# mLSTM layer: denominators from sums kept as rows instead of columns, context scores first

**Profiler page.** The page is one execution under the profiler, slowest core; times in us unless marked ns, Lnnn a source line. Parts: engine busy times, 40 slices in busy tenths (PEclk is TensorE's granted clock), DMA queues, the critical chain, the costliest instruction groups (busy, mean ns, idle before and its releaser), DMA issues.

```text
span 2675.7 us, 39086 instructions
## 1 busy us (share of the span) xinstructions
PE 2524.6 (94%) x16497; PEld 2190.1 (82%) x16497; DVE 1205.5 (45%) x1878; ACT 860.3 (32%) x1690; POOL 1379.7 (52%) x791
## 2 busy tenths in 40 slices
PE   7999998889999997989999999999999998999987
PEld 6986666879999996988987987997897898866667
DVE  3155555446666668524323322422425314455553
ACT  3134443135455447113311321321322102254431
POOL 3544444636666666562645545545545454445542
PEclk8999998899999998989999999989989999999998
DMA  7342210325555552330212211212211332310001
GB/s 260 95 135 83 83 58 16 111 82 171 168 163 165 169 148 76 103 104 33 89 48 79 74 55 64 96 44 68 89 48 48 118 119 52 95 29 20 27 25 62
DMA packets 297025, 238.90 MB, mean 89 GB/s; under 512 B 61150, under 2 KB 280864, under 8 KB 295828
## 3 DMA queue, kind: packets, MB, share of 16 engines
q1 hardware_dynamic: 290784, 205.10, 25.7%
q10 hardware_dynamic: 2404, 21.22, 2.0%
q0 software_dynamic: 3664, 10.09, 1.1%
HBM read 212.28 MB, written 24.09 MB: 88 GB/s over the span
## 4 chain that ended last, share of the span: by engine, by line
PE 88%; DVE 6%; ACT 3%; POOL 1%; DMA 1%; issue 1%; ACTq 0%; SPq 0%; DVEq 0%; POOLq 0%
PE ps L255 12%; PE ps L259 12%; PE ps L258 12%; PE ps L248 5%; PE ps L250 4%; PE ps L249 4%; PE ps L1599 4%; PE ps L1602 4%; PE ps L1603 4%; PE ps L1189 4%; PE ps L1253 3%; PE ps L2690 3%; PE ps L1235 3%; PE ps L1700 2%; PE ps L452 2%; PE ps L1133 2%
## 5 line engine op out<-in xcount | busy, mean ns | idle before, releaser
L274 POOL TENSOR_TENSOR w_hi<-ring,ones 128x1024 fp32r<-128x1024 f32 x212 | 412.8, 1947 | 619.3 <-DMA ring<-in_mla_w_in_dram 124.2
L275 POOL TENSOR_TENSOR w_lo<-ring,w_hi 128x1024 fp32r<-128x1024 f32 x212 | 519.6, 2451 | 16.7
L255 PE MATMUL ps<-h_hi,w_hi 128*128 128x320 f32 x1248 | 401.2, 321 | 25.5 <-DVE yT_r L2101 11.3
L259 PE MATMUL ps<-h_hi,w_lo 128*128 128x320 f32 x1248 | 390.3, 313 | 0.0
L258 PE MATMUL ps<-h_lo,w_hi 128*128 128x320 f32 x992 | 309.1, 312 | 0.0
L1398 POOL TENSOR_TENSOR room<-room 128x640 f32<-128x640 f32 (+1 forms) x148 | 164.7, 1149 | 240.4 <-DVE room L1338 240.4
L255 PEld LDWEIGHTS ps<-h_hi,w_hi 128*128 128x128 f32 x1248 | 238.6, 191 | 35.6 <-issue 10.7
L258 PE MATMUL ps<-yT_r,w_hi 128*128 128x320 f32 x768 | 240.2, 313 | 0.0
L259 PEld LDWEIGHTS ps<-h_hi,w_lo 128*128 128x128 f32 x1248 | 238.4, 191 | 0.0
L1599 PE MATMUL ps<-h_hi,w_hi 128*128 128x320 f32 x736 | 235.2, 320 | 3.0 <-DVE room L2005 3.0
L1603 PE MATMUL ps<-h_hi,w_lo 128*128 128x320 f32 x736 | 227.5, 309 | 0.0
(11 more groups left out here) (394 smaller groups left out, 5582.5 us busy)
## 6 DMA issues: line engine op xcount, KB each, us to landing
yT<-in_ada_w_dram SPq DMA_DIRECT2D x28, 1024.0 KB, 7.3
ring<-in_ssd_w_in_dram SPq DMA_DIRECT2D x48, 512.0 KB, 6.4
ring<-in_ml_w_in_dram SPq DMA_DIRECT2D x48, 512.0 KB, 4.4
room<-acs_rows SPq DMA_DIRECT2D x80, 256.0 KB, 4.9
ring<-in_mla_w_in_dram SPq DMA_DIRECT2D x24, 512.0 KB, 4.8
hT<-in_ada_w_dram SPq DMA_DIRECT2D x12, 1024.0 KB, 5.0
room<-in_ada_w_dram SPq DMA_DIRECT2D x8, 1024.0 KB, 12.2
ring<-in_mla_w_out_dram SPq DMA_DIRECT2D x16, 512.0 KB, 4.3
```

Of the source, the lines that this page charges most:

```text
L255: mm = pe.matmul(wide(b)[:, c], hi, x_hi[:, c], start=start, stop=False)
L259: mm = pe.matmul(wide(b)[:, c], lo, x_hi[:, c], start=False, stop=stop)
L274: pool_t.after(pool.tensor_tensor(hi, raw, one.broadcast_to(raw.shape), ALU.mult))
L275: pool.tensor_tensor(lo, raw, hi.bitcast(F32), ALU.subtract).then_inc(w_split, 1)
```

**Starting point.**

| | value |
|---|---|
| time, median of 3 (range) | 2688.64 us (2674.21 to 2689.13) |
| profiled execution, its own time | 2677.39 us |
| its span | 2675.7 us |
| TensorE (PE) busy | 2524.6 us, 94% |
| weight loads (PEld) busy, beside PE | 2190.1 us, 82% |
| GpSimd / VectorE / ScalarE busy | 1379.7 / 1205.5 / 860.3 us |
| PE's share of the chain that ended last | 88% |
| mean granted TensorE clock | 0.963 of full |

**Task.**

```python
def mlstm_scan(q, k, v, ig, lf, c0, n0, m0):
...
        wmat = jnp.exp(dmat - m_i[..., None]).astype(qc.dtype)
        g_inter = jnp.exp(m_inter - m_i)
        s = jnp.einsum('bihk,bjhk->bhij', qc, kc) * wmat
        num = (jnp.einsum('bhij,bjhv->bihv', s, vc).astype(F32)
               + g_inter.swapaxes(1, 2)[..., None] * jnp.einsum('bihk,bhkv->bihv', qc, cs).astype(F32))
        den = jnp.sum(s, axis=-1).astype(F32) + g_inter * jnp.einsum('bihk,bhk->bhi', qc, ns).astype(F32)
        denom = jnp.maximum(jnp.abs(den), jnp.exp(-m_i))
        hc = (num / denom.swapaxes(1, 2)[..., None]).astype(qc.dtype)
...
```

**Patch.** The sums are made as rows. Two columns standing in the array, one of ones beside one of zeros (`m_sel`), take the sums of the weighted scores while the scores move, forward sums to row 32 and backward sums to row 33 of bank 3; four normaliser columns stand while 512 columns of queries move, to rows 0 to 3. ScalarE copies both groups of rows to `m_srow` (two new copies per head), TensorE turns them to the columns of bank 3 that VectorE reads as before. Ones still move against the two context tiles. The context block of the scores comes first of the five, in TensorE's order, in ScalarE's weights and in VectorE's products. The pieces of the sums stand between the same tiles of the output gate, and the last of them now comes before tile 4 and not behind it. One semaphore is dropped (`m_lf_ready`; `m_gates_read` counts to 2 in its place), and GpSimd sets the three columns of `m_sel`.

```diff
...
@@ -2290,11 +2290,14 @@
+        m_srow = k_flat[:, 4 * DH:5 * DH]
+        SUMS, QN = slice(32, 34), slice(0, 4)
         k_ctx = [(ada_rows[:, 0:P], ada_rows[:, P:2 * P], tri[:, 0], tri[:, 1])[k] for k in range(KH)]
         gate_w = tri[:, 0].rearrange("p (k n) -> p k n", n=16)
 
         R_BC, R_G, R_M, R_GI, R_EN, R_WE = 0, 2, 4, 6, 12, 14
 
+        SCORE_ORDER = (LC, 0, 1, 2, 3)
...
@@ -2497,6 +2500,8 @@
+            for n, v in enumerate((0.0, 1.0, 0.0)):
+                pool.memset(m_sel[:, n:n + 1], v).then_inc(masks_made, 1)
...
@@ -2621,8 +2626,8 @@
-                for j in range(NT):
-                    if j == 0:
+                for j in SCORE_ORDER:
+                    if j == SCORE_ORDER[0]:
...
@@ -2650,22 +2655,41 @@
-            def sums(h, tokens_of):
-                if tokens_of[0] == 0:
-                    pe.wait_ge(S["m_sw_ready"], NT * h + NT)
-                    if h == 0:
-                        pe.wait_ge(S["m_n_high"], 2)
-                for i in tokens_of:
-                    at = 8 * i
-                    for d, a, j, st, sp_ in blocks(i):
-                        mm = pe.matmul(bank(3)[:, at + d:at + d + 1], a, ones[:, 0:1], start=st, stop=sp_)
-                    for k in range(KH if i < LC else 0):
-                        n0 = n0_both[:, KH * h + k:KH * h + k + 49:16]
-                        pe.matmul(bank(3)[:, at + 2:at + 6], q_hi[:, k, i * P:(i + 1) * P], n0, start=(k == 0), stop=False)
-                        mm = pe.matmul(bank(3)[:, at + 2:at + 6], q_lo[:, k, RAW_LAT + i * P:RAW_LAT + (i + 1) * P], n0,
-                                       start=False, stop=(k == KH - 1))
-                if tokens_of[-1] == NT - 1:
-                    mm.then_inc(S["m_den_done"], 1)
+            def memory_rows(h):
+
+                pe.wait_ge(S["m_sw_ready"], NT * h + 1)
+                if h == 0:
+                    pe.wait_ge(S["m_n_high"], 2)
+                for k in range(KH):
+                    n0 = n0_both[:, KH * h + k:KH * h + k + 49:16]
+                    pe.matmul(bank(3)[QN, 0:LAT], n0, q_hi[:, k, 0:LAT], start=(k == 0), stop=False)
+                    mm = pe.matmul(bank(3)[QN, 0:LAT], n0, q_lo[:, k, RAW_LAT:RAW_LAT + LAT], start=False, stop=(k == KH - 1))
+                mm.then_inc(S["m_sums_done"], 1)
+
+            def sum_rows(h, js):
+                for j in js:
+                    pe.wait_ge(S["m_sw_ready"], NT * h + j + 2)
+                    if h == 0 and j == 0:
+                        pe.wait_ge(masks_made, MASKS + 5)
+                    pe.matmul(bank(3)[SUMS, j * P:LAT], m_sel[:, 1:3], m_sw[:, j, 0:LAT - j * P], start=(j == 0), stop=False)
+                    mm = pe.matmul(bank(3)[SUMS, 0:(j + 1) * P], m_sel[:, 0:2], m_sw[:, j, LAT - j * P:TOK], start=False,
+                                   stop=(j == LC - 1))
+                if js[-1] == LC - 1:
+                    mm.then_inc(S["m_sums_done"], 1)
+
+            def sum_columns(h):
+                pe.wait_ge(S["m_srow_copied"], 2 * h + 2)
+                for i in range(LC):
+                    c = slice(i * P, (i + 1) * P)
+                    mm = pe.transpose(bank(3)[:, 8 * i + 2:8 * i + 6], m_srow[QN, c], ident[QN, QN])
+                mm.then_inc(S["m_sums_done"], 1)
+                pe.wait_ge(S["m_sums_done"], 4 * h + 3)
+                for i in range(LC):
+                    c = slice(i * P, (i + 1) * P)
+                    mm = pe.transpose(bank(3)[:, 8 * i:8 * i + 2], m_srow[SUMS, c], ident[SUMS, SUMS])
+                for d, a, _, st, sp_ in blocks(LC):
+                    mm = pe.matmul(bank(3)[:, 8 * LC + d:8 * LC + d + 1], a, ones[:, 0:1], start=st, stop=sp_)
+                mm.then_inc(S["m_sums_done"], 1)
...
@@ -2708,13 +2732,13 @@
-                sums(h, (0,))
+                memory_rows(h)
+                sum_rows(h, (0, 1))
                 tile(h, "o", 2)
-                sums(h, (1,))
+                sum_rows(h, (2, 3))
                 tile(h, "o", 3)
-                sums(h, (2,))
+                sum_columns(h)
                 tile(h, "o", 4)
-                sums(h, (3, 4))
...
@@ -2884,6 +2908,11 @@
+
+            def copy_row(h, n):
+                act.wait_ge(S["m_sums_done"], 4 * h + n + 1)
+                r = (QN, SUMS)[n]
+                act.activation(m_srow[r], bank(3)[r, 0:LAT], ACT.Copy).then_inc(S["m_srow_copied"], 1)
...
@@ -2957,8 +2986,13 @@
-                for i in range(NT):
-                    read_o(h, i)
+                read_o(h, 0)
+                read_o(h, 1)
+                copy_row(h, 0)
+                read_o(h, 2)
+                copy_row(h, 1)
+                read_o(h, 3)
+                read_o(h, 4)
...
@@ -3022,9 +3056,10 @@
-            def weighted(h, j):
-                dve.wait_ge(S["m_s_done"], NT * h + j + 1)
-                dve.wait_ge(S["m_w_ready"], NT * h + j + 1)
+            def weighted(h, n):
+                dve.wait_ge(S["m_s_done"], NT * h + n + 1)
+                dve.wait_ge(S["m_w_ready"], NT * h + n + 1)
+                j = SCORE_ORDER[n]
...
@@ -3037,7 +3072,7 @@
-                dve.wait_ge(S["m_den_done"], h + 1)
+                dve.wait_ge(S["m_sums_done"], 4 * h + 4)
...
```

More of the change, by code:

```diff
@@ L2284, in hybrid_flow_step @@
         m_stat, m_mv, m_sd = c_(NT, 6), c_(NT, 2), c_(NT)
-        m_m0, m_new = c_(2), c_(2)
+        m_m0, m_new, m_sel = c_(2), c_(2), c_(3)
         m_kw = m_row.rearrange("p a b -> p (a b)")[:, 0:2 * DH].rearrange("p (d n) -> p d n", d=2)
@@ L2333, in hybrid_flow_step @@
         y3_hi += [wide_r[:, 8 + n] for n in range(4)]
-        sems("m_small_loaded", "m_gates_loaded", "m_gates_done", "m_gates_read", "m_softplus", "m_lf_ready", "m_rows_turned", "m_rows_copied",
+        sems("m_small_loaded", "m_gates_loaded", "m_gates_done", "m_gates_read", "m_softplus", "m_rows_turned", "m_rows_copied",
              "m_scanned", "m_rows_exp", "m_rows_stored", "m_n_high",
              "m_pj_done", "m_rd_a", "m_rd_v", "m_tap0", "m_conved", "m_x_ready", "m_row_loaded", "m_masked", "m_w_ready",
-             "m_s_done", "m_sw_ready", "m_den_done", "m_init_done", "m_num_done", "m_i_read", "m_r_ready", "m_t_ready", "m_h_ready",
+             "m_s_done", "m_sw_ready", "m_sums_done", "m_srow_copied", "m_init_done", "m_num_done", "m_i_read", "m_r_ready", "m_t_ready", "m_h_ready",
              "m_var_ready", "m_sd_ready", "m_ln_ready", "m_kt_done", "m_kw_ready", "m_c_done", "m_c_copied_a",
@@ L2413, in ml_rows_pe @@
             if d == 0:
-                pe.wait_ge(S["m_lf_ready"], 1)
+                pe.wait_ge(S["m_gates_read"], 2)
             else:
@@ L2445, in ml_gates_dve @@
             dve.scalar_tensor_tensor(out=fl(m_lf), in0=fl(m_gt), scalar=0.0, in1=fl(m_lf), op0=ALU.min,
-                                     op1=ALU.subtract).then_inc(S["m_lf_ready"], 1)
+                                     op1=ALU.subtract).then_inc(S["m_gates_read"], 1)
         def ml_scans_dve(dve, d):
@@ L3160, in ml_dve @@
                     k_low(h, i)
-                for j in range(NT):
-                    weighted(h, j)
+                for n in range(NT):
+                    weighted(h, n)
                 denominators(h)
```

**Forecast.** TensorE was taken to bound the kernel, with sums of 7.7 us per head before and after. Of about 15 us lost to the clock, 12 us off the profiled execution gave 2668 us, range 2650 to 2688.

**Effect.** The edit saved 0.66% of the run time.

| | before | after |
|---|---|---|
| median (range) of 12 runs each | 2689.35 us (2674.21 to 2697.25) | 2666.59 us (2657.21 to 2677.74) |
| ratio, 95% interval | | 0.9934 [0.9914, 0.9954] |
| profiled execution, its span | 2675.7 us | 2661.3 us |
| mean granted TensorE clock | 0.963 | 0.968 |
| TensorE passes (PE instructions) | 16497 | 16337 |

A forecast was written before the change was run, and what follows sets the result against it.

The forecast's parts named there:

- TensorE alone bounds the stretch from the scores to the weighted values: Through the sums and the products behind them TensorE is busy without a gap, so only its own list counts.
- ScalarE's new copies: Two row copies per head, claimed to fall beside an output gate tile of about 2.9 us, off the path.
- VectorE's reciprocals: Claimed off the path, with over 10 us of forward memory products ahead of their first need.
- At full clock nothing is won: One head's sums: 76 passes at 0.101 us before, 7.7 us; the new rows, turns and wait after, again 7.7 us.
- What moves is the clock: With one or four columns moving per loaded tile the granted clock falls; with 512 moving, most of the loss returns.
- The loss to the clock: Over sums, gate tiles and memory products of the four heads: about 15 us in all, most of it expected back.
- 1.3 + 2.8 us and some tenths: Head 1's loss: sum and tile 6.20 us against 4.90, then memory products at 0.43 instead of 0.24 us a pass.
- The way to the slower side: Clock falls over products with two or four standing columns too: 6 us more per head, near 2705 us; slower 0.05.

**Why the prediction was right.**

The forecast was 2668 us and the change measured 2666.59 us. The main cause of the 18 us is TensorE's granted clock. The old sums loaded 128x128 weights for every one or four columns that moved; over them, in gate tiles between them and in the memory products behind them, the clock fell to its lower level (1.2 of 2.4 GHz). With the new sums, which let 128 to 512 columns move past a few standing ones, it stays at 1.00 from the scores to the weighted values, where the four heads had 0.97, 0.92, 0.89 and 0.89, and these four stretches are 19.7 us shorter. Point by point:

- *TensorE alone bounds the stretch from the scores to the weighted values; ScalarE's new copies and VectorE's reciprocals are off the path.* Right. TensorE was busy in all of the 60.31 us of head 1 before and in 55.29 of 55.35 us after, so ScalarE's copies cost it at most 0.06 us. With the new order alone VectorE finished earlier (busy 7.75 us per stretch in place of 10.9 to 15.1 us) and the time was unchanged, ratio 1.0010.
- *At full clock nothing is won: 7.7 us of sums per head before and 7.7 us after.* Nearly right. The new sums measured 7.7 us per head. The old ones were put a little low: all 76 passes were counted at 0.101 us, but the 32 with queries took 0.113 us, which makes 8.1 us. With the old passes all kept, in their old order, and only made to move 128 columns each, the stretch was 55.65 us at clock 1.00, against 55.35 us of the change: about 0.3 us per head, 1.2 of the 19.7 us, may be the new form's own gain.
- *What moves is the clock.* Right, and shown both ways. The old form with 128 columns per pass kept the clock at 1.00 and took the whole gain, ratio 0.9915 [0.9890, 0.9941]; the new form with 72 of the old thin passes added per head fell to 0.90 to 0.95 and lost 19 us beyond what those passes take.
- *The loss to the clock is about 15 us, of which 12 us come back.* The direction was right, this term was sized too small. The four stretches shrank by 19.7 us, by head 1.9, 5.0, 6.4 and 6.4 us, and at a clock of 1.00 nothing of the loss is left in them. The estimate read head 1 rather closely (1.3 + 2.8 us and some tenths) and put heads 2 and 3 slightly below it, where the clock fell once more than in head 1, in the gate tile behind the first sums (0.21 us a product in place of 0.12 us); and it held back a fifth for the turns, over which the clock stayed at 1.00. That the forecast came out within 2 us is in part luck: the 12 us, too few by 6 to 8, were taken from the profiled execution, 2677.39 us, which lies 12 us under the median of 12 runs, and two errors cancelled. Taken from the median known then, 2688.64 us, they give 2677 us.
- *The way to the slower side: the clock falls over products with two or four standing columns too.* It did not happen: over the rows, with four or two standing columns and up to 512 moving, every window shows 1.00.

The Trainium skill ("TensorE: Matmul & The Clock Gate", Part 1, What's actually happening) says that the clock follows "how busy the PE has been recently", and in "Why this matters for your kernels" it warns of idle gaps between bursts of products. Idle gaps are not what the trace shows here: TensorE was busy in 6.20 of 6.20 us of the sums and gate tile whose mean clock was 0.75. (The ends of products are modelled in the profile, so this says that pass followed pass, not how full the array was.) What cured it with the smallest edit was to pad the moving side: with the ones alone widened from 1 to 128 columns, one line, the ratio to the kernel before was 0.9946 [0.9921, 0.9970].

**What to carry to other kernels.**

When equal pieces of work take unequal times on a TensorE that never waits (57.2, 60.3, 61.8 and 61.8 us here), read the granted clock by stretch before counting passes; length times clock says what is to be won (221 of 241 us here). Passes that loaded 128 columns of weights to move one column cost their own 0.1 us here and, where the clock had fallen over them, half the speed of the products behind (0.43 us a pass in place of 0.23 us). Let the many columns move and the few stand, or simply pad the moving side: a pass that moved 128 columns of ones took 0.111 us, one that moved a single column 0.101 us. The padding needed no new layout, only columns to the right of each sum that could be overwritten.

**What the runs showed of the hardware.**

The clock fell with no idle time in the profile: it fell over passes that followed each other at 0.1 us without a gap, and in head 1 it was still low for 5.8 us of dense products behind them (0.43 us a pass in place of 0.23 us).

Few standing columns did not lower it: over passes with two or four standing and 128 to 512 moving columns the granted clock was 1.00 (4.11 us of them in one piece in head 1, and the whole stretch in all four heads).

VectorE's small operations on eight or ten columns took 0.17 us or ten times that. This is the timeline of VectorE in the kernel before, head 1, at the reciprocals (start us, us, engine, line):

```profile
1577.43 1.83 DVE L3046 TENSOR_TENSOR room<-room 128x8 f32<-128x8 f32 x1
1579.30 0.16 DVE L3047 COPY room<-ps 128x2 f32<-128x2 f32 x1
1579.37 0.15 DVE L3048 TENSOR_TENSOR room<-room,ps 128x8 f32<-128x8 f32 x1
1579.56 2.15 DVE L3049 SCALAR_TENSOR_TENSOR room<-room 128x10 f32<-128x10 f32 x1
1581.74 1.82 DVE L3051 TENSOR_TENSOR room<-room 128x10 f32<-128x10 f32 x1
1583.60 0.22 DVE L3052 RECIPROCAL room<-room 128x10 f32<-128x10 f32 x1
```

and of GpSimd at the same time:

```profile
1577.34 1.89 POOL L274 TENSOR_TENSOR w_hi<-ring,ones 128x1024 fp32r<-128x1024 f32 x1 [25.81 <-DMA ring<-in_state_mlstm_c_dram]
1579.31 2.37 POOL L275 TENSOR_TENSOR w_lo<-ring,w_hi 128x1024 fp32r<-128x1024 f32 x1
1581.64 1.90 POOL L274 TENSOR_TENSOR w_hi<-ring,ones 128x1024 fp32r<-128x1024 f32 x1
1583.61 2.40 POOL L275 TENSOR_TENSOR w_lo<-ring,w_hi 128x1024 fp32r<-128x1024 f32 x1
```

Each long one ends with the GpSimd operation that was running: 1577.43 + 1.83 and 1577.34 + 1.89 are 1579.26 and 1579.23 us. In these rows only operations with two inputs in SBUF (`room`) are long; those with an input in PSUM (`ps`), or with one input, like the reciprocal at 1583.60 us, are not. The Trainium skill ("SBUF — State Buffer", Who interferes with whom) states that a VectorE instruction with two SBUF inputs contends with a GpSimd instruction that reads SBUF, and the trace agrees. In the kernel after, the reciprocals come before GpSimd begins, at 1580.15 us in this head, and the same operation takes 0.17 us:

```profile
1573.95 0.17 DVE L3081 TENSOR_TENSOR room<-room 128x8 f32<-128x8 f32 x1
```

It is worth nothing here, since TensorE did not wait for it.
